# Top-k search of the prompt: two bits in each of the attention's steps 7 to 14, keys picked from step 24 on

**Profiler page.** How to read it: one execution, slowest core, us unless ns; L and a number is a source line. 1 busy time by engine, 2 the same in 40 slices (tenths; PEclk the granted TensorE clock), 3 DMA queues, 4 the chain that set the end, 5 groups by cost and what they waited for, 6 DMA issues and landing times. The chain is left out here.

```text
span 3984.0 us, 52142 instructions
## 1 busy us (share of the span) xinstructions
PE 3487.5 (88%) x18285; PEld 2867.8 (72%) x18285; DVE 1916.3 (48%) x3316; ACT 1149.0 (29%) x2081; POOL 955.0 (24%) x918
## 2 busy tenths in 40 slices
PE   5988989986889999999799866885898699999998
PEld 4666766664789999888677723543366599999786
DVE  3244551223745545354445565899223655454343
ACT  3222222222511111233322144673353411111232
POOL 0000000001344444333111131121333244443332
PEclk6989999996989999999899666896898899999999
DMA  2111101101511111355221014363434311111454
GB/s 68 41 33 33 33 17 43 38 12 55 170 48 46 44 46 45 92 156 158 80 76 48 19 41 146 129 219 109 144 91 140 116 48 42 47 42 39 140 167 136
DMA packets 153898, 318.42 MB, mean 80 GB/s; under 512 B 22825, under 2 KB 73050, under 8 KB 153710
## 3 DMA queue, kind: packets, MB, share of 16 engines
q1 hardware_dynamic: 130414, 261.23, 21.0%
q0 software_dynamic: 16384, 44.06, 3.4%
q10 hardware_dynamic: 6912, 10.77, 0.9%
HBM read 287.49 MB, written 28.47 MB: 79 GB/s over the span
## 5 line engine op out<-in xcount | busy, mean ns | idle before, releaser
L57 PE MATMUL f_ps<-h,f_w 128*128 128x384 f32 (+1 forms) x2112 | 690.7, 327 | 22.9 <-POOL f_w L1309 22.9
L58 PE MATMUL f_ps<-h,f_w 128*128 128x384 f32 (+1 forms) x2112 | 688.4, 326 | 0.0
L59 PE MATMUL f_ps<-h,f_w 128*128 128x384 f32 (+1 forms) x2112 | 686.5, 325 | 0.0
L57 PEld LDWEIGHTS f_ps<-h,f_w 128*128 128x128 f32 x2112 | 398.2, 189 | 23.2 <-POOL f_w L1309 23.2
L58 PEld LDWEIGHTS f_ps<-h,f_w 128*128 128x128 f32 x2112 | 399.5, 189 | 0.0
L59 PEld LDWEIGHTS f_ps<-h,f_w 128*128 128x128 f32 x2112 | 398.6, 189 | 0.0
L1307 POOL TENSOR_TENSOR f_w<-f_w,f_one 128x1024 fp32r<-128x1024 f32 x88 | 210.7, 2395 | 572.6 <-PE f_ps L59 563.7
L413 DVE TENSOR_TENSOR d_w<-d_w 128x1024 fp32r<-128x1024 f32 x132 | 195.5, 1482 | 308.5 <-ACT d_w L352 307.6
L57 PE MATMUL d_psy<-d_w,d_l 128*128 128x512 f32 x792 | 311.4, 393 | 15.0 <-DVE d_w L413 15.0
L58 PE MATMUL d_psy<-d_w,d_l 128*128 128x512 f32 x792 | 310.5, 392 | 0.0
L59 PE MATMUL d_psy<-d_w,d_l 128*128 128x512 f32 x792 | 310.4, 392 | 0.0
(11 more groups left out here) (455 smaller groups left out, 6283.4 us busy)
## 6 DMA issues: line engine op xcount, KB each, us to landing
d_w<-in_w_down SPq DMA_DIRECT2D x132, 512.0 KB, 3.6
f_w<-in_w_up SPq DMA_DIRECT2D x88, 512.0 KB, 3.6
r_w<-in_w_rec SPq DMA_DIRECT2D x16, 1024.0 KB, 5.8
a_ring<-in_pool_ck POOLq DMA_DIRECT2D x64, 256.0 KB, 4.8
a_ring<-in_pool_ck SPq DMA_DIRECT2D x64, 256.0 KB, 4.5
a_ring<-in_pool_cv SPq DMA_DIRECT2D x64, 256.0 KB, 4.5
a_ring<-in_pool_cv POOLq DMA_DIRECT2D x64, 256.0 KB, 4.7
r_w<-in_w_out_rec SPq DMA_DIRECT2D x24, 512.0 KB, 3.7
```

Of the source, the lines that this page charges most:

```text
L57: pe.matmul(out, lhs[0], rhs[0], start=first, stop=False)
L58: pe.matmul(out, lhs[0], rhs[1], start=False, stop=False)
L59: return pe.matmul(out, lhs[1], rhs[0], start=False, stop=last)
```

**Timings so far.**

| what | value |
|---|---|
| median of three runs | 3982.97 us |
| profiled execution, its own time | 3985.69 us |
| its span (first to last instruction) | 3984.0 us |
| mean granted clock of TensorE, as a share of 2.4 GHz | 0.90 |
| PE busy | 3487.5 us, 88% |
| DVE busy | 1916.3 us, 48% |
| ACT busy | 1149.0 us, 29% |
| POOL busy | 955.0 us, 24% |

**Computes.**

```
sc = einsum('bqhd,bsd->bqhs', qi, ki) * D_IDX ** -0.5
score = einsum('bqh,bqhs->bqs', wi * H_I ** -0.5, relu(sc))
_, idx = lax.top_k(where(mask, score, -inf), n_sel)          # n_sel = 256
sd = softmax over the keys in idx only, for the four sparse heads
```

**Patch.** In steps 7 to 14 the search does two bits one after the other instead of one; in the other steps up to 23 one. So 32 bits are done in 24 steps (0 to 23), and `MATCH_FROM` falls from 32 to 24: the seven matches go from steps 32 to 35 to steps 24 to 27. `searched(i)` gives the bits of step i: one bit in steps 0 to 6, bits 7 and 8 in step 7, up to bits 21 and 22 in step 14, bit 23 in step 15, up to bit 31 in step 23, none from step 24 on. ACT's counts move with the bits. Nothing else moves: PE's order, the sample's own search (one bit for each of steps 6 to 37), the ring's loads and the parts stay where they were.

```diff
-        MATCH_FROM = len(BITS)
+        TWICE = range(7, 15)
+        MATCH_FROM = len(BITS) - len(TWICE)
+
+        def searched(i):
+
+            k0 = i + sum(x < i for x in TWICE)
+            return range(k0, min(k0 + 1 + (i in TWICE), len(BITS)))
...
-                if 0 < i < len(BITS):
-                    count_below(i)
+                for k in searched(i):
+                    if k:
+                        count_below(k)
...
-                if i < len(BITS):
-                    search(BITS[i])
+                for k in searched(i):
+                    search(BITS[k])
```

**Forecast.** DVE was taken to set the pace from step 16 to 35, PE and loads after. Front +27.1 and tail -21.0 sum to +6.1: 3991.8 for the profiled execution, 3989 for the median, range 3976 to 4001.

**Effect.** New time over old: 1.0020, so close to no change.

The changed kernel takes 3991.31 us (median of 20 runs, 3987.07 to 3995.53), the kernel before 3984.01 us beside it (20 runs, 3980.81 to 3987.13): ratio 1.0020, 95% interval 1.0013 to 1.0027. So the change costs 7.3 us (5 to 11 by the interval), which is 0.2% and on the slow side, where the prediction put it. It had said that such a change can't be told from none; with 20 runs of each it can, since the interval leaves out 1. The profiled execution took 3992.28 us (span 3990.6); the sum of the prediction for it was 3991.8.

The account below looks back on a forecast made before the run.

Parts of the forecast that it names:

- The front: Steps 7 to 15: eight added bits cost 35.8 us, waits take up 11.9, three further costs; +27.1, bounds 21 and 35.
- ACT's part copy: Steps 7 to 10: the later copy delays the next step's first scores; +0.8 us in all, bounds 0 to 5.6.
- the sign that the prediction had named for a dearer front: Waits left at the first maxima of steps 8 to 13 would show the front costs more than forecast.
- The slow second products: Steps 10 and 11: second score product takes 3.62 us there too, after longer PE waits; +2.0, bounds 0 and 4.
- Followed everywhere: The skill's throttled-clock rule puts all four gated steps at the slow end: 5.6 instead of 0.8 us, front +32.
- Step 15: Second-maximum wait of 2.65 us goes, a wait for ACT's counts replaces it; +0.4, bounds -2.65 and +2.2.
- The tail: Steps 24 to 40: four bits leave, matches move to 24 to 27; 174.8 us becomes 153.8, -21.0, bounds -38 and -3.
- PE's pass: Step 27 to first value part in step 33: six passes of 6.25 us at full clock set the pace, taken as 38.
- The +1.5 for a low clock in the first passes after the matches: After step 27, the first pass or two cost more at 1.2 GHz; +1.5 us.
- The clock in steps 28 to 32: Rival: PE-bound steps after the matches run below clock 0.85, passes 8.4 us instead of 6.25; +13, 4002; chance 0.20.
- the ring's rival: From step 33, every value part waits for its loads, 7.5 us instead of 6.2; +9, 3998; chance 0.12.
- DVE's pace: Rival: six passes at DVE's 31 us, parts at 5.0, front only 23.9; -14, 3969; chance 0.08.

Follow-up runs that it names:

- experiment 5: Changed kernel, but in steps 8 to 11 the first of the two bits is done between the step's two maxima; 3974.68 us beside 3983.98, ratio 0.9975.
- experiment 3: Changed kernel, but the eight second bits stand in steps 16 to 23 instead of 7 to 14; 3996.99 us, ratio 1.0036.
- experiment 1: Changed kernel's two bits in steps 7 to 14, but matches left in steps 32 to 35; 3987.41 us beside 3981.5, ratio 1.0014.
- experiment 4: Changed kernel, but second-stage cached-value loads bring 256 of 512 columns; 3982.81 us beside 3981.5, ratio 1.0002.
- experiment 6: Kernel before, but the seven matches come singly at the ends of steps 40, 44, 46, 48, 50, 53, 56; 3949.0 us beside 3983.98, ratio 0.9913.

**Why the prediction was right.**

- **The front**, +27.1 predicted, +26.2 measured up to step 15. Step by step the waits read at the first maxima were taken up as summed: step 12 +2.97 (4.47 - 0.69 - 0.80 = 2.98), step 13 +0.91 (0.93), step 14 +4.53 (4.47). That waits behind the search hide nothing is shown by experiment 5, which only moves the bit ahead of them, and that a bit without a wait ahead costs its 4.47 by experiment 3. That the whole came out within 1.0 us is partly luck: the misses below (-0.9 in the front, +1.35 in steps 16 to 23, -1.6 in the tail, +2.1 behind it) nearly cancel.
- **ACT's part copy** was sized at 0.8 and cost about 1.5: step 8 +0.3 and step 9 +1.2 above their waits' balance, where 0.25 and 1.15 of wait were left at the first maxima, the sign that the prediction had named for a dearer front; both have first scores of 3.62 behind ACT's copy. The slow second products were sized right (+2.0; steps 10 and 11 are +4.14 and +3.39 against 4.19 and 3.25), but one reading under them was wrong: the clock didn't fall during PE's 2.66 us of waiting in step 10. The trace of the kernel before has it at 1.00 in that wait and at 0.70, partly full and partly half, in the product behind it (length, busy times, clock, DMA share, GB/s):

```profile
2471.56:2474.22 2.66, 0.00 (x2) 0.03 (x1) 1.23 (x1) 1.21 (x2) 0.31 (x1) 1.00 0.96 343
2474.22:2476.84 2.62, 2.62 (x7) 0.63 (x7) 0.00 (x0) 0.00 (x0) 0.00 (x0) 0.70 0.41 156
```

- Followed everywhere, as the prediction put it, the rule of the Trainium skill ("TensorE: Matmul & The Clock Gate", "What's actually happening") that the throttled clock is the default would have made all the gated scores slow and the front +32. The trace agrees for the second products, four of 3.62, and for the first scores of steps 8 and 9, 3.62 each, and not for those of steps 10 and 11, 1.92 and 2.57.
- **Step 15** was sized at +0.4 beside its 2.20; it came out 1.7 lower. The wait of 2.65 did go, but the one for ACT's counts that took its place is 1.50, and not 3.
- **Steps 16 to 23** were to stay as they were, and took 1.35 more: 1.1 in step 17, where two maxima wait 0.37 and 0.72 for PE, and 0.2 in step 22. Not seen ahead, and not the same in all kernels with this front (steps 16 and 17 take 0 more in experiment 1, 3.8 in experiment 4).
- **The tail** up to step 40, -21.0 predicted, -22.6 measured: steps 24 to 27 72.1 (72.7), from there to the end of the first value part 40.3 (38 + 1.5), then 6.2 a part (6.2). PE's pass as the next pace held by experiment 1, the ring by experiment 4. The +1.5 for a low clock in the first passes after the matches did not come there; the clock of the steps 28 to 30 with the start of 31, and of step 32:

```profile
2739.90:2763.20 23.30, 21.50 (x226) 14.43 (x226) 17.30 (x46) 12.27 (x27) 7.12 (x13) 1.00 0.83 281
2766.10:2774.20 8.10, 7.73 (x30) 6.20 (x29) 5.05 (x14) 4.77 (x11) 0.00 (x0) 0.50 0.16 64
```

  Steps 28 to 31 run at the full clock, but for the end of 31 (0.93 in that step), and take 6.2, 7.1, 6.1 and 6.8; step 32 takes 8.2 at 1.2 GHz, behind a pause of 2.16 us of PE that the earlier trace rows show in the kernel before too. So the term had about the right size in the wrong place, which is luck.
- **Steps 41 to 46** were to be unmoved, and took back 2.1 us: step 44 takes 1.95 more (10.41 to 12.36) and step 45 1.2 more, and steps 41 to 43 gave 0.9. Counted from the end of step 40's `mix`, PE starts its scores there at the same time in both (21.2 and 21.3 later). Then the same products, the scores of steps 44 and 45, take longer; before, and after:

```profile
2836.81 1.15 PE L1974 MATMUL a_pss<-kd_t,q_all 128*16 128x512 f32 x2
...
2842.49 1.02 PE L1974 MATMUL a_pss<-kd_t,q_all 128*16 128x512 f32 x2 [2.34 <-ACT a_p L2225]
```

```profile
2841.43 1.89 PE L1981 MATMUL a_pss<-kd_t,q_all 128*16 128x512 f32 x2
...
2848.04 1.86 PE L1981 MATMUL a_pss<-kd_t,q_all 128*16 128x512 f32 x2 [2.34 <-ACT a_p L2232]
```

  0.74 and 0.84 of the 2.1 are these two: PE's lower clock, 0.88 and 1.00 while they ran before, 0.50 and 0.50 after. I had looked at the clock only between the matches and step 33; what set it here no run tells apart. In experiment 1, with the matches in their old place, steps 41 to 46 are unmoved (48.6). It is what made the trace's sum 7 instead of 5.
- **The rivals.** The clock in steps 28 to 32 is 0.87, just above the 0.85 from which it was to decide, but as a mean of 1.00 in steps 28 to 30 and 0.50 in step 32: the passes right after the matches, which the rival would have slow, are not. Nearly every part waits for DMA, as the ring's rival has it, but they end 6.2 apart, not 7.5. DVE's pace falls in experiment 1.

What the prediction didn't ask is where else DVE's work could go. It had the two facts that make the change a good one in another order: the 5 us of wait at the second maxima, and DVE's low share after step 35.

**What to carry to other kernels.**

On an engine that works in order a wait is free time only for work that stands ahead of it: put the work between the two instructions of which the second waits (experiment 5: 17 us less for the same instructions), and not into the step with the most idle time. Taking a bound away brings the gap down to the next pace and no further: read that next pace (here PE's pass of 6.6 us and the ring's 6.2 us a part) from the trace before the sum is made. Work that the bound engine must do is cheapest where another engine has the pace: the matches cost 50 us in steps 32 to 35, and about 8 in steps 41 to 56.

**What the runs showed of the hardware.**

PE's clock is not to be read from the pause ahead of an instruction. The same product took 1.92 after a wait of 2.76 us, 3.62 after 2.71 (rows above), and 2.62 after 2.66; the granted clock while it ran was 0.97, 0.50 and 0.70.

In experiment 6 the loads ran at 357 GB/s with the DMA engines at 0.99 (steps 36 to 40), the highest of all stretches read here; before, it was 309 at 0.90. The Trainium skill, "DMA: Bandwidth & Descriptors", section "Where 436 GB/s comes from", gives about 358 GB/s as the limit of a core's share of the memory; the trace comes near it with its 357. The same section also has a measured 425 GB/s for one large transfer, and no run here shows what held the loads at 357.
